# Attention phases reordered, and the last convolution span's statistics and the split of w_out placed among the sample steps

## What was changed

The order of the attention phases becomes prompt head 0, prompt head 1, sample head 0, sample head 1. The sample steps use only banks 0 and 2 for scores, so the last span's statistics move to banks 1 and 3. The split of w_out, the mean, centring, squares and variance of the last span, and the high parts of the first two tiles are placed between the four sample steps on each engine. TensorE waits for the root of the variance ahead of the first projection matmul, and the first reload of x waits for the last span's output.

```diff
--- before.py
+++ after.py
@@ -433,10 +433,10 @@
         def attention_phases():
 
             n = 0
-            prompt, sample = (0, SP_TOK // P), (SP_TOK // P, SS_TOK // P)
-            for j, (t0, nt) in ((0, prompt), (0, sample), (1, sample), (1, prompt)):
-                yield j, t0, nt, n
-                n += nt
+            for t0, nt in ((0, SP_TOK // P), (SP_TOK // P, SS_TOK // P)):
+                for j in range(NKV):
+                    yield j, t0, nt, n
+                    n += nt
 
         phases = list(attention_phases())
         STEPS = sum(ph[2] for ph in phases)
@@ -447,10 +447,10 @@
 
         def mixed_by(q):
 
-            return (phases[3][3] + q if q < PROMPT_TILES else phases[2][3] + q - PROMPT_TILES) + 1
-
-
-        STAT_BANK = (((3, 0, SS_TOK),), ((6, 0, FIRST),), ((4, 0, 512), (5, 512, SP_TOK - FIRST)))
+            return (phases[1][3] + q if q < PROMPT_TILES else phases[3][3] + q - PROMPT_TILES) + 1
+
+
+        STAT_BANK = (((3, 0, SS_TOK),), ((6, 0, FIRST),), ((1, 0, 512), (3, 512, SP_TOK - FIRST)))
 
         def tile_parts(t_mix, t_c, q):
 
@@ -538,6 +538,7 @@
 
             for p in range(NPAIR):
                 if p == 0:
+                    sp.wait_ge(conv_out, 3 * CC)
                     sp.wait_ge(mixed, STEPS)
                 else:
                     sp.wait_ge(x1_ready, 2 * p)
@@ -845,7 +846,7 @@
 
             def high_weights(k):
                 act.wait_ge(w_out_loaded, 16)
-                act.wait_ge(scores_ready, HEADS_ALL)
+                act.wait_ge(scores_ready, SP_TOK // P * NKV * QPK)
                 act.activation(w_hi[:, k, :], w_out_sb[:, k, :], ACT.Copy).then_inc(w_hi_ready, 1)
 
 
@@ -872,18 +873,18 @@
                     if s and h == 3:
                         inv_rows_out(s - 1)
                     probs_out(n + h, h, nt)
-            for k in range(3):
-                high_weights(k)
+                if t0 and l == 0:
+                    for k in range(3 if j == 0 else 2):
+                        high_weights(6 * j + k)
+                if t0 and l == 1 and j == 0:
+                    for k in range(3, 6):
+                        high_weights(k)
+                    squares(2)
+                if t0 and l == 1 and j == 1:
+                    tile_high(0)
+                    tile_high(1)
             inv_t_out(STEPS - 1)
-            high_weights(3)
             inv_rows_out(STEPS - 1)
-            high_weights(4)
-            high_weights(5)
-            squares(2)
-            high_weights(6)
-            high_weights(7)
-            tile_high(0)
-            tile_high(1)
             root(2)
             silu_span(2)
 
@@ -1283,11 +1284,14 @@
                         turn_inv(s - 1)
                     if h == 2:
                         weigh(s, 0)
+                if t0 and j == 0 and l == 0:
+                    pe.wait_ge(probs_ready, s * QPK)
+                    mean(2)
+                if t0 and j == 1 and l == 0:
+                    variance(2)
             weigh(STEPS - 1, 1)
             turn_inv(STEPS - 1)
-            mean(2)
             spread_inv(STEPS - 1)
-            variance(2)
             pe.wait_ge(probs_ready, HEADS_ALL)
 
 
@@ -1336,6 +1340,7 @@
                 return last
 
             pe.wait_ge(w_lo_ready, KC)
+            pe.wait_ge(root_ready, 3)
             pe.wait_ge(mixed, STEPS)
             pe.wait_ge(router_loaded, 16)
             pe.wait_ge(pick_made, 3)
@@ -1343,7 +1348,6 @@
                 project_out(2 * p, 0)
                 project_out(2 * p, 1)
                 if p:
-                    pe.wait_ge(root_ready, 3)
                     turn_x1(p - 1)
                 if p >= 2:
                     turn_logits(p - 2)
@@ -1776,7 +1780,7 @@
 
                 def step_taps(m):
                     if t0 == 0:
-                        first, last = (LATE * (3 * (PROMPT_TILES * j + l) + i) // (3 * PROMPT_STEPS) for i in (m, m + 1))
+                        first, last = (LATE * (3 * s + i) // (3 * PROMPT_STEPS) for i in (m, m + 1))
                         some_taps(2, CC * AHEAD + first, CC * AHEAD + last)
                 maximum_of(n + 2)
                 if s >= 2:
@@ -1788,13 +1792,18 @@
                 step_taps(2)
                 invert(s)
                 maximum_of(n + 5)
+                if t0 and j == 0 and l == 0:
+                    for k in range(3):
+                        low_weights(k)
+                    centre(2)
+                if t0 and j == 0 and l == 1:
+                    for k in range(3, 6):
+                        low_weights(k)
+                if t0 and j == 1 and l == 0:
+                    low_weights(6)
+                    low_weights(7)
             mix(STEPS - 2)
-            for k in range(3):
-                low_weights(k)
             mix(STEPS - 1)
-            centre(2)
-            for k in range(3, KC):
-                low_weights(k)
             tile_low(0)
             tile_low(1)
```

## The program it belongs to

```python
def conformer_conv(u, conv_w, conv_b, ln_g, ln_b):
    val, gate = jnp.split(u, 2, axis=-1)
    a = val * jax.nn.sigmoid(gate)
    y = lax.conv_general_dilated(a, conv_w, window_strides=(1,), padding=((CONV_PAD, CONV_PAD),),
                                 dimension_numbers=('NWC', 'WIO', 'NWC'), feature_group_count=D_CONV)
    y = layer_norm(y + conv_b, ln_g, ln_b)
    return jax.nn.silu(y)

def encoder_layer(...):
    ...
    attn_out = blocked_gqa_attention(q, k, v)
    conv_out = conformer_conv(u, conv_w, conv_b, conv_ln_g, conv_ln_b)
    mix = jnp.concatenate([attn_out, conv_out], axis=-1) @ w_out
    x = x + gate1 * mix
    h2 = rms_norm(x, norm_ffn) * (1 + scale2) + shift2
    x = x + gate2 * expert_choice_ffn(h2, w_router, w_gate, w_up, w_down)
```

## Baseline

| | us |
|---|---|
| median of 3 runs | 1549.63 |
| lowest, highest | 1547.74, 1550.12 |
| time of the profiled execution | 1550.12 |
| span of the profiled execution | 1548.1 |
| PE (TensorE matmul) busy | 1449.1 (94%) |
| DVE (VectorE) busy | 1118.1 (72%) |
| ACT (ScalarE) busy | 799.0 (52%) |
| attention, start of the scores to start of the projection | 349.22 to 583.86 |

### One profiled run, no edit

The page is one execution under the profiler, slowest core; times in us unless marked ns, Lnnn a source line. Parts: engine busy times, 40 slices in busy tenths (PEclk is TensorE's granted clock), DMA queues, the critical chain, the costliest instruction groups (busy, mean ns, idle before and its releaser), DMA issues.

```text
span 1548.1 us, 27140 instructions
## 1 busy us (share of the span) xinstructions
PE 1449.1 (94%) x10061; PEld 1078.7 (70%) x10061; DVE 1118.1 (72%) x1586; ACT 799.0 (52%) x1312; POOL 192.7 (12%) x210
## 2 busy tenths in 40 slices
PE   4999999889999989988399999999999999999996
PEld 1777787537878867765277777777777777777774
DVE  1258988898868876357677877778777787877774
ACT  2222232147777773232456666566665666655662
POOL 0022012200000001121101101211011211111110
PEclk9999999989999999998599999999999999999998
DMA  9400001453000002233878888988889898889951
GB/s 339 161 1 28 28 1 55 158 223 111 2 2 1 2 28 82 96 126 124 314 247 283 293 283 282 305 289 295 276 290 303 283 303 273 290 287 301 304 181 17
DMA packets 113682, 281.31 MB, mean 182 GB/s; under 512 B 10581, under 2 KB 16825, under 8 KB 110552
## 3 DMA queue, kind: packets, MB, share of 16 engines
q1 hardware_dynamic: 105944, 259.54, 47.5%
q0 software_dynamic: 7680, 20.98, 6.0%
HBM read 259.51 MB, written 20.97 MB: 181 GB/s over the span
## 4 chain that ended last, share of the span: by engine, by line
PE 83%; DVE 6%; ACT 6%; DMA 2%; issue 1%; POOL 1%; SPq 0%; ACTq 0%; DVEq 0%; POOLq 0%
PE banks L1434 11%; PE banks L1409 11%; PE banks L1414 10%; PE banks L1410 10%; PE banks L1094 8%; PE banks L1303 7%; PE banks L1105 6%; PE banks L1254 4%; PE banks L1231 4%; PE banks L1241 4%; ACT xs_t L973 2%; DVE c_t L1634 2%; DMA ada<-in_ada_w 2%; PE banks L1441 1%; PE banks L1467 1%
## 5 line engine op out<-in xcount | busy, mean ns | idle before, releaser
L1939 DVE TENSOR_TENSOR low<-raw,high 128x1024 fp32r<-128x1024 f32 x384 | 447.9, 1219 | 1.0
L952 ACT ACTIVATE high<-raw 128x1024 fp32r<-128x1024 f32 x384 | 380.5, 1052 | 0.8
L1634 DVE SCALAR_TENSOR_TENSOR c_t<-a_t,taps,c_t 128x256 f32<-128x256 f32 (+2 forms) x360 | 215.2, 663 | 0.5
L1409 PE MATMUL banks<-high,x_hi 128*128 128x512 f32 x512 | 208.5, 407 | 0.0
L1410 PE MATMUL banks<-high,x_lo 128*128 128x512 f32 x512 | 200.1, 391 | 0.0
L1414 PE MATMUL banks<-low,x_hi 128*128 128x512 f32 x512 | 158.6, 391 | 1.1 <-DVE low L1939 1.1
L1094 PE MATMUL banks<-h_t,w_u 128*128 128x256 f32 x640 | 144.0, 383 | 1.2 <-DVE h_t L1584 1.2
L1094 PEld LDWEIGHTS banks<-h_t,w_u 128*128 128x128 f32 x640 | 121.3, 192 | 17.2 <-issue 1.4
L1409 PEld LDWEIGHTS banks<-high,x_hi 128*128 128x128 f32 x512 | 96.1, 188 | 32.9 <-issue 13.6
L1434 PE MATMUL banks<-raw,xs_t 128*32 128x256 f32 x2048 | 118.7, 384 | 0.0
L1736 DVE TENSOR_REDUCE negmax<-banks 128x1 f32<-128x1024 f32 (+1 forms) x80 | 85.0, 1063 | 43.0 <-PE banks L1231 42.8
(11 more groups left out here) (223 smaller groups left out, 2198.5 us busy)
## 6 DMA issues: line engine op xcount, KB each, us to landing
raw<-in_w_gate SPq DMA_DIRECT2D x128, 512.0 KB, 4.6
raw<-in_w_up SPq DMA_DIRECT2D x128, 512.0 KB, 5.9
raw<-in_w_down SPq DMA_DIRECT2D x64, 1024.0 KB, 5.1
ada<-in_ada_w SPq DMA_DIRECT2D x24, 1024.0 KB, 8.3
w_u<-in_w_in SPq DMA_DIRECT2D x4, 1024.0 KB, 19.3
x_in<-in_x_prompt SPq DMA_DIRECT2D x4, 1024.0 KB, 5.0
w_out_sb<-in_w_out SPq DMA_DIRECT2D x1, 4096.0 KB, 13.7
x_again<-in_x_prompt SPq DMA_DIRECT2D x4, 1024.0 KB, 5.7
```

The source lines that it names most:

```text
L952: act.activation(high[c % RING][:, :], raw[ph][:, k, :], ACT.Copy).then_inc(hi_ready, 1)
L1409: pe.matmul(bank(b + h), s_hi_k, w_high[:, half], start=(k == 0), stop=False)
L1634: dve.scalar_tensor_tensor(out=c_t[s][:, c, :], in0=a_t[:, c, bass.ds(k + o, n)], scalar=taps[:, c, bass.ds(k, 1)], in1=c_t[s][:, c, :], o ...
L1939: dve.tensor_tensor(low[ph][:, k, :], raw[ph][:, k, :], high[c % RING][:, :].bitcast(F32), ALU.subtract).then_inc(lo_ready, 1)
```

## Measured

The edit cost 0.86% of the run time.

The changed kernel took 1561.97 us (median of 4 runs, 1559.69 to 1565.7) against 1549.79 us for the kernel before in the same runs: ratio 1.0086, 95% interval 1.0067 to 1.0104. It is slower by about 12 us, where about 8 us slower was forecast (1557 us, range 1550 to 1563 us).

The account below looks back on a forecast made before the run. The prediction took the sample steps, with little room on in-order engines, as the limit: -10.6 us in the tail, +16.8 us for insertions and +2 us for the clock give about +8 us, so 1557 us, range 1550 to 1563 us.

Parts of the forecast that it names:

- -10.6 us behind the last step: Tail between the last attention step and the output projection: gets shorter, an estimated 6 us instead of 16.6, gain about 10.6 us.
- +16.8 us for the insertions: Sample steps: work inserted on engines that run in order holds up the next heads, together about 16.8 us longer.
- +2 us for the clock: TensorE: stalls lower its clock for a few microseconds each, 2 us added to the sum.
- the sample steps have no room: Sample steps: little room, since in 28 us ScalarE is busy 21.24 us and TensorE 26.71 us.
- The three insertions at 7, 5.6 and 4.2 us: Sample steps: w_out copies, low parts and centring about 7 us; copies and squares 5.6; variance 4.2, up to 6.9.
- The first price: Insertion one in the sample steps: w_out copies and low parts 4.6 us, then centring 3.27 us, given as about 7 us.
- the 4.2 us for the variance: Insertion three, TensorE in the sample steps: variance takes 4.2 us at full clock, up to 6.9 us as before.
- everything behind keeps its length and only shifts: Projection and experts behind attention: keep their order and shift as a whole, with no cost in the sum.

## Looking back

### Why the forecast had the direction right and the size too small

**Main cause of the measured 12 us.** Work was moved from behind the last attention step to between the four short sample steps, which form a ring from TensorE to VectorE to ScalarE and back, with each engine working through its list in order. There it costs more than it did behind the last step. With the new order of the phases and nothing inserted, the sample steps are 4.7 us apart; with the insertions they are 12.58, 11.62 and 11.44 us apart, 21.5 us more in all. Behind the last step, from the last transpose of the inverse sums to the projection, the change saves 13.1 us against the same order without insertions (18.27 to 5.17 us), 11.6 us against the kernel before (16.75 to 5.17 us). And TensorE, stalled in the ring, is granted a lower clock, which costs in the inserted variance, in the steps, in the projection and in the stretch ahead of the first expert.

**The sum beside the traces.** The forecast had -10.6 us behind the last step, +16.8 us for the insertions and +2 us for the clock, 8.2 us in all, and nothing elsewhere. The traces are best compared from the first weighing of the values in attention, since the start of the scores ahead of it varies. From there to the projection the changed kernel takes 9.1 us more than the kernel before (8.2 us in a second trace). That this is near the forecast is in part luck: against the new order alone, the steps cost 21.5 us where 18.8 were summed, and the stretch behind the last step gave back 13.1 us where 10.6 were. The rest of the 12 us lies behind, where the forecast had nothing: 2.3 us in the projection and 2.2 us between it and the gather for the first expert, less 1.0 us in the experts (1.7, 2.3 and 1.6 us in the second trace). Ahead of the first weighing the two kernels differ by 0.2 us.

**That the sample steps have no room: right.** The forecast took this from ScalarE being busy 21.24 us and TensorE 26.71 us in 28 us, a window with prompt work in it; in the sample steps alone they are busy 11.45 and 13.24 us of 14.10. With only the statistics between the steps these grew by 6.6, 3.2 and 5.6 us; with only the split of w_out by 4.7, 5.5 and 3.8 us. VectorE, busy 6.33 us of those 14.10, hid neither: its part stands ahead of the next maximum in its own list. Together the two sets cost 21.5 us and not the sum of 29.3, since they overlap in part with each other.

**The three insertions at 7, 5.6 and 4.2 us: right in size, with two prices that its rows don't bear out.** With transposes of the identity filling all but one of TensorE's longer stalls, the intervals grew by 7.4, 5.8 and 4.0 us, 17.2 in all, beside the forecast of 16.8. Without the filling they grew by 7.9, 6.9 and 6.7 us. The first price was a chain of 4.6 us for copies and low parts and 3.27 us for centring, which makes 7.9 and not 7. No row shows the 4.2 us for the variance: as many matmuls took 4.49 us in the mean, and the variance took 4.49 us with the filling and 6.34 without.

**The clock at 2 us: the step that failed.** The forecast allowed a few microseconds of lower clock behind each stall and put 2 us in the sum, with no cost behind the attention. Filling the stalls with transposes whose results nobody reads took 4.7 us off the kernel's time (1561.97 to 1557.26 us) although no wait was made shorter. Between landmarks it is more: from the first weighing to the gather for the first expert it takes 400.82 us with the filling, and 407.57 and 406.22 us in two traces without it. The variance took 4.49 instead of 6.34 us, and the first 144 projection matmuls, three tiles, 32.91 instead of 34.86 us. The granted clock shows it: 0.76 in the sample steps of the changed kernel against 1.00 in those of the kernel before and 0.89 with the filling; 0.79 in the first 10 us of the projection against 1.00 in both others. TensorE had stood idle for 3.04 and then 4.15 us in the steps, and for 2.89 us right ahead of the projection. In the profile a full-clock matmul of the projection starts 0.23 us behind the one ahead of it, a half-clock one 0.42 us. The Trainium skill ("TensorE: Matmul & The Clock Gate", "Part 1: The HAM clock gate") has the array's clock at one of two levels, 1.2 or 2.4 GHz, with the low one as the default that activity releases. By that rule the filling should help without touching any wait, and the trace agrees: 0.89 against 0.76 in the sample steps, and 4.7 us less for the kernel. This is not all that the clock took: the stall in the second sample step wasn't filled, and with the filling the clock was still at half from 564.0 to 570.6 us behind it.

**The gain behind the last step, 10.6 us: right.** It was 11.6 us against the kernel before; 5.2 us stayed where 6 were estimated. That this stretch could shrink so far took both moves. With the split of w_out alone taken out of it, it was 19.88 us, no shorter than the 18.27 us with everything in it, since the split had been hidden beside mean, centring, squares and variance. With the statistics alone taken out it was still 13.82 us, for the eight copies that make the high part of w_out and for their low parts.

**That everything behind keeps its length and only shifts: wrong in two places.** The projection took 141.40 us (140.76 in the second trace) against 139.09 us. Its first tiles ran 1.9 us longer, for the clock. With the new order, the new banks and the two added waits alone it took 140.31 and 140.32 us, 1.2 us more than before, in its last tiles: from 100 to 130 us behind its start the granted clock was 0.72 there, and 0.77 in the kernel before and in the changed kernel. Why it differs is open, so about a microsecond of such a difference need not be due to the insertions. And from the last projection matmul to the gather for the first expert it took 35.6 and 35.75 us in two traces of the changed kernel, against 33.4 us in the kernel before. It took 35.67 us with only the statistics moved, 33.4 us with only the order changed or only the split moved, and 34.39 us with everything moved and the stalls filled. The stretch runs at a granted clock of 0.59 in the changed kernel, 0.69 in the kernel before and 0.64 with the filling, so stalls far ahead of it seem to have a part in it; how they act over more than 100 us is not shown.

**The order of the phases: a term that was left out.** It is small. From the first weighing to the projection the order without insertions takes 222.46 and 222.42 us against 221.49 us in the one trace of the kernel before, so the new order costs about 1 us there. The kernel's time, 1553.31 us, is 3.8 us over the kernel before, and 2.5 us of this lie ahead of the first weighing (2.1 us in the second trace), in code that is the same. The scores began some 6 us later there (355.30 and 354.80 against 349.22 us); in the kernel before, 3.5 us were lost again in the first prompt step, where TensorE stood idle for 2.56 us and then ran at half the clock. In two traces of the changed kernel the scores began at 350.21 and 352.21 us. Why the same code runs at another pace there is open. It does not touch the verdict on the insertions, which is read behind the first weighing.

### What to carry to other kernels

Before moving work into a gap, find out whether it is a gap: where heads or tiles pass from engine to engine in a ring, an engine that is half busy still holds up the ring for nearly the whole length of what is put into its list. Work that runs beside a chain is hidden already, and moving it out gains nothing unless the chain goes too. Price each stall of TensorE twice, once for the wait and once for the matmuls behind it at half the clock; if the stall must stay and a PSUM bank is free, transposes whose results nobody reads can buy part of the second price back, here 4.7 us.

### What the runs showed of the hardware that I had not expected

- Idle times of TensorE of only 3 to 4 us were followed by low clock for several microseconds. The granted clock was 0.50 from 559.4 to 566.0 us behind the stall of 3.04 us, and again from 569.6, inside the stall of 4.15 us, to 579.6 us. So the variance took 6.34 us for the work of 4.49, without any idle time directly ahead of it. In the first prompt step of the kernel before, 2.56 us of idle time went with a clock of 0.50 from 353.3 to 360.0 us; with 1.64 us in the same place the clock stayed at 1.00.
- With 16 transposes, 2.68 us of work, in the stall of 4.15 us, the clock was high from 571 us to the projection; 28 more stood in the two stalls right ahead of the projection, so the 16 are not shown to be enough alone.
- Executions of different kernels with the same code ahead of the scores reached them between 349.22 and 356.47 us. The granted clock from 40 to 80 us, 0.89 to 0.98, does not order them: the latest start had 0.95 there, and one at 352.21 us had 0.98. A change of 0.3% in a whole kernel can lie in such a place, so a small change is to be judged between landmarks around it. The landmark must lie behind the varying code too: by the first scores the order alone seemed 2.6 us faster than the kernel before, by the first weighing it is 1.0 us slower.
